# Queries and keys of the first head pair from x times the norm's vector, the root applied behind the products, and zeros on TensorE ahead of them

**Trace summary.** How to read it: one execution, slowest core, us unless ns; L and a number is a source line. 1 busy time by engine, 2 the same in 40 slices (tenths; PEclk the granted TensorE clock), 3 DMA queues, 4 the chain that set the end, 5 groups by cost and what they waited for, 6 DMA issues and landing times.

```text
span 1838.2 us, 30347 instructions; the slowest of 8 cores (1836.3 to 1839.1 us)
## 1 busy us (share of the span) xinstructions
PE 1802.0 (98%) x11128; PEld 885.7 (48%) x11128; DVE 1130.9 (62%) x1627; ACT 842.5 (46%) x1008; POOL 448.5 (24%) x442
## 2 busy tenths in 40 slices
PE   5999999999999999999999999999999999999997
PEld 2666544444444444444466665444444444444443
DVE  5755743336777377567785657333477755765777
ACT  5688862224543044044448888322345412422444
POOL 1000000006433034034630000000354412421445
PEclk9999999999999999999999999999999999999999
DMA  8421212221422222322042221222222222222224
GB/s 218 65 33 27 44 30 35 35 35 18 70 35 41 40 35 31 50 37 35 11 71 32 35 32 31 35 35 35 35 47 38 44 41 32 41 38 41 33 31 183
DMA packets 59904, 84.39 MB, mean 46 GB/s; under 512 B 25568, under 2 KB 29792, under 8 KB 59744
## 3 DMA queue, kind: packets, MB, share of 16 engines
q0 software_dynamic: 33760, 60.40, 21.8%
q1 hardware_dynamic: 26000, 22.06, 4.2%
HBM read 129.44 MB, written 8.39 MB: 75 GB/s over the span
## 4 chain that ended last, share of the span: by engine, by line
PE 93%; DVE 2%; DMA 2%; issue 1%; SPq 1%; ACT 1%; POOL 0%; DVEq 0%; POOLq 0%; ACTq 0%
PE ps L587 52%; PE ps L771 15%; PE ps L642 6%; PE ps L756 6%; PE ps L661 4%; PE ps L727 3%; PE ps L734 3%; PE ps L594 3%; DMA xs<-xt 2%; SPq L509 1%; DVE hs L966 1%; DVE tv L1202 1%; DVE yst L966 0%; PE ps L706 0%; PE ps L577 0%
## 5 line engine op out<-in xcount | busy, mean ns | idle before, releaser
L587 PE MATMUL ps<-hs,ring 128*128 128x512 bf16 x4608 | 1049.6, 380 | 2.2 <-DVE gm L1104 1.6
L587 PEld LDWEIGHTS ps<-hs,ring 128*128 128x128 bf16 x4608 | 447.7, 98 | 535.3 <-issue 8.9
L873 ACT ACTIVATE Pt<-ps 128x1024 bf16<-128x1024 f32 (+1 forms) x320 | 279.3, 895 | 64.9 <-PE ps L642 57.6
L771 PE MATMUL ps<-hid,ring 128*128 128x512 bf16 x1408 | 305.9, 379 | 0.0
L1202 DVE SCALAR_TENSOR_TENSOR tg<-ps,pv,tg 128x1024 f32<-128x1024 f32 (+2 forms) x176 | 225.8, 1283 | 91.9 <-ACT tg L931 82.3
L443 POOL TENSOR_TENSOR hid<-tg,tv 128x1024 bf16<-128x1024 f32 x82 | 193.1, 2354 | 356.5 <-DVE tv L1202 347.8
L1202 DVE SCALAR_TENSOR_TENSOR tv<-ps,pv,tv 128x1024 f32<-128x1024 f32 (+2 forms) x176 | 225.8, 1283 | 69.8 <-ACT tv L931 60.2
L931 ACT ACTIVATE tg<-ps,pv 128x1024 f32<-128x1024 f32 x88 | 106.0, 1204 | 320.4 <-PE ps L587 320.4
L771 PEld LDWEIGHTS ps<-hid,ring 128*128 128x128 bf16 x1408 | 137.4, 98 | 166.5 <-issue 2.0
L931 ACT ACTIVATE tv<-ps,pv 128x1024 f32<-128x1024 f32 x88 | 106.0, 1205 | 183.9 <-PE ps L587 183.9
L642 PE MATMUL ps<-qz,kz 72*128 72x512 bf16 (+3 forms) x640 | 169.9, 346 | 0.4 <-ACT Pt L873 0.4
(11 more groups left out here) (84 smaller groups left out, 1255.6 us busy)
## 6 DMA issues: line engine op xcount, KB each, us to landing
ring<-w_up POOLq DMA_DIRECT2D x88, 256.0 KB, 4.1
ring<-w_in POOLq DMA_DIRECT2D x64, 256.0 KB, 4.9
xs<-xt SPq DMA_DIRECT2D x16, 512.0 KB, 18.1
yt<-yst SPq DMA_DIRECT2D x16, 512.0 KB, 2.7
ring<-w_down POOLq DMA_DIRECT2D x32, 224.0 KB, 4.1
ring<-w_ab POOLq DMA_DIRECT2D x16, 256.0 KB, 4.0
ring<-w_out POOLq DMA_DIRECT2D x16, 256.0 KB, 4.9
ring<-w_down POOLq DMA_DIRECT2D x16, 256.0 KB, 4.4
```

What stands on the lines that cost most here:

```text
L587: ins = t.matmul(bank(b), w[:, kc, :], hs[:, c, kc, :], start=(kc == 0), stop=(kc == 7))
L771: ins = t.matmul(bank(b), w[:, kc, :], hid[:, kc, chunk(c)], start=(kc == 0), stop=(kc == hi - lo - 1))
L873: a.activation(Pt[:, pi, 0:w], ps[:, sl * 1024:sl * 1024 + w], AF.Exp, scale=0.125).then_inc(act.sem, act.mark("E", l, s))
```

**Starting point.**

| | us |
|---|---|
| three executions | 1840.38, 1889.41, 1925.73 |
| the profiled execution | 1840.38 |
| its span, slowest core | 1838.2 on the page, 1836.3 to 1839.1 over the cores |
| TensorE busy | 1802.0 (98%) |
| VectorE busy | 1130.9 (62%) |
| ScalarE busy | 842.5 (46%) |
| GpSimd busy | 448.5 (24%) |

**Computes.**

```python
D_MODEL, BATCH, SEQ, DEPTH = 1024, 8, 2048, 2
HEAD_DIM, ATTN_HEADS, MOBA_BLOCK, MOBA_TOPK = 64, 8, 256, 3

def rms_norm(x, g):
    xf = x.astype(jnp.float32)
    y = xf * lax.rsqrt(jnp.mean(xf * xf, axis=-1, keepdims=True) + RMS_EPS)
    return (y * g.astype(jnp.float32)).astype(x.dtype)

for layer in range(DEPTH):
    h = rms_norm(x, norm_mix_g[layer])
    proj = h @ w_in[layer]                       # (B, S, 4096)
    q, k, v, u, gates = jnp.split(proj, splits, axis=-1)
    y_a = moba_attention(q, k, v) @ w_branch_a[layer]     # own block causal + 3 best past blocks
    y_b = multiscale_pool(u, w_pool[layer], pool_scale[layer]) @ w_branch_b[layer]
    g = jax.nn.sigmoid(gates)
    x = x + (g[:, :, 0] * y_a + g[:, :, 1] * y_b) @ w_out[layer]
    h = rms_norm(x, norm_ffn_g[layer])
    x = x + conv_gated_mlp(h, w_up[layer], conv_w[layer], conv_b[layer], w_down[layer])
return rms_norm(x, norm_final_g)
```

**Change tried.** In layer one, queries and keys of the first pair are computed from x times the norm's vector (VectorE makes rows 0 to 2 of a tile and ScalarE rows 3 to 7; all of tile 0 is VectorE's); the root's inverse, of which ScalarE writes a second copy to SBUF, is multiplied into the products in PSUM, and ScalarE copies them to `qz` and `kz`. The rows of `hs` are then overwritten with the normalised ones for values and the second pair's keys. The squares of tiles 1 to 3 move from ScalarE to GpSimd. Tile 3 is normalised, and its values projected, between the first steps of the attention. Two weight tiles load ahead of x, two after its tile 0. The vector of constants loads in two parts, and x lies in the chip's memory in blocks of a quarter tile. TensorE multiplies 150 times zeros (128x128) before the first product.

```diff
-            w1 = [("v", nxt, 3)] + ks[:3] + us[1]
+            w1 = [("v", 0, 3)] * ((l, m) == (0, 0)) + [("v", nxt, 3)] + ks[:3] + us[1]
...
-    empty = {6: 0, 7: 0}
+    empty = {6: 1, 7: 5} if l == 0 else {6: 0, 7: 0}
...
-    x_d = din("xt", [NCH, 128, 8, 512])
+    x_d = din("xt", [NCH, 4, 128, 2, 512])
...
+            refill(2)
             g.dma_start(out=cb[:, :], in_=cb_d).then_inc(cb_in, lands(cb_in, "cb"))
             pool.wait_ge("x", 0, 3)
-            refill(4)
-            pool.wait_ge("x", 3, 3)
-            refill(RING - 4)
+            refill(2)
             g.dma_start(out=kz[64:72, :, :, :], in_=oh_d).then_inc(oh_in, lands(oh_in, "oh", 0))
+            for c in range(1, NCH):
+                for j in range(4):
+                    if c >= 2:
+                        pool.wait_ge("stat", 0, c - 2)
+                    pool.wait_ge("x", c, j)
+                    g.tensor_tensor(sq[:, c % 2, 2 * j:2 * j + 2, :], xs[:, c, 2 * j:2 * j + 2, :],
+                                    xs[:, c, 2 * j:2 * j + 2, :], ALU.mult).then_inc(pool.sem, pool.mark("sq", 0, c, j))
+                if c == 2:
+                    refill(1)
+            refill(RING - 5)
             g.dma_start(out=wpl[:, :, :, :], in_=w_pool_d).then_inc(wpl_in, lands(wpl_in, "wpl"))
...
-                done = {(l, "q", 0), (l, "k", 0), (l, "v", 0)}
+                done = {(l, "q", 0), (l, "k", 0)} if l == 0 else {(l, "q", 0), (l, "k", 0), (l, "v", 0)}
...
-            s.dma_start(out=pv[:, :], in_=pvec_d).then_inc(pv_in, lands(pv_in, "pv"))
+            s.dma_start(out=pv[:, 0:PV_CW0], in_=pvec_d[:, 0:PV_CW0]).then_inc(pv0_in, lands(pv0_in, "pv first"))
             for c in range(NCH):
                 for j in range(4):
-                    s.dma_start(out=xs[:, c, 2 * j:2 * j + 2, :], in_=x_d[c, :, 2 * j:2 * j + 2, :]).then_inc(
+                    s.dma_start(out=xs[:, c, 2 * j:2 * j + 2, :], in_=x_d[c, j]).then_inc(
                         x_in[c][j], lands(x_in[c][j], "x", c, j))
+            s.dma_start(out=pv[:, PV_CW0:], in_=pvec_d[:, PV_CW0:]).then_inc(pv_in, lands(pv_in, "pv"))
...
+            def first_projections():
+
+                pe.wait_ge("btok zero")
+                for k in range(150):
+                    t.matmul(bank(7, 0, 128), btok[:, :], btok[:, :], start=True, stop=True)
+                for c in range(NCH):
+                    bq = FIRST_BANKS["q", c]
+                    wq, wk = weights(0, "q", 0), weights(0, "k", 0)
+                    claim(bq, "q", 0, 0, c)
+                    claim(bq + 1, "k", 0, 0, c)
+                    for kc in range(8):
+                        pe.wait_ge("xg", c, kc)
+                        ins = t.matmul(bank(bq), wq[:, kc, :], hs[:, c, kc, :], start=(kc == 0), stop=(kc == 7))
+                        if kc == 7:
+                            ins.then_inc(pe.sem, pe.mark("Pq", 0, 0, c))
+                        ins = t.matmul(bank(bq + 1), wk[:, kc, :], hs[:, c, kc, :], start=(kc == 0), stop=(kc == 7))
+                        if kc == 7:
+                            ins.then_inc(pe.sem, pe.mark("Pk", 0, 0, c))
+                    if c == 3:
+                        used(0, "q", 0)
+                        used(0, "k", 0)
+                    stat(0, c)
+                    if c > 0:
+                        bv = FIRST_BANKS["v", c - 1]
+                        w = weights(0, "v", 0)
+                        claim(bv, "v", 0, 0, c - 1)
+                        project_v(w, 0, c - 1, bv, 0, 4).then_inc(pe.sem, pe.mark("Pv", 0, 0, c - 1))
+                        w = weights(0, "k", 1)
+                        claim(bv + 1, "k", 0, 1, c - 1, also=("k other", 0, 1, c - 1))
+                        project(w, 0, c - 1, bv + 1).then_inc(pe.sem, pe.mark("Pk", 0, 1, c - 1))
+
             def mixer(l):
                 n = MIX[l]
                 use = 0
-                for c in range(NCH):
-                    if l == 0 and c < 3:
-                        stat(n, c + 1)
+                if l == 0:
+                    first_projections()
+                for c in range(NCH if l > 0 else 0):
...
+                    if c == 0:
                         stat(n, 3)
-                    if l == 0 and c == 2:
-                        w = weights(l, "k", 1)
-                        for c1 in range(3):
-                            claim(use % 6, "k", l, 1, c1, also=("k other", l, 1, c1))
-                            project(w, n, c1, use % 6).then_inc(pe.sem, pe.mark("Pk", l, 1, c1))
-                            use += 1
-                        use -= 3
...
-            stat(0, 0)
...
-                act.wait_ge("pv")
+                act.wait_ge("pv first")
                 act.wait_ge("stat", n, c)
                 a.activation(bank(b), bank(b), AF.Ln, bias=pv[:, PV_EPS:PV_EPS + 1], scale=1.0 / D).then_inc(
                     act.sem, act.mark("log", n, c))
                 act.wait_ge("log", n, c)
+                if n == 0:
+                    if c >= 2:
+                        act.wait_ge("k scaled", c - 2)
+                    a.activation((tA, tB)[c % 2][:, :], bank(b), AF.Exp, scale=-0.5).then_inc(
+                        act.sem, act.mark("rstd copy", c))
                 a.activation(bank(b), bank(b), AF.Exp, scale=-0.5).then_inc(act.sem, act.mark("rstd", n, c))
 
...
-            def first_squares(c):
+            def first_rows(c, *rows):
+                for kc in rows:
+                    act.wait_ge("x", c, kc // 2)
+                    a.activation(hs[:, c, kc, :], xs[:, c, kc, :], AF.Copy,
+                                 scale=pv[:, GCOL[0] + kc:GCOL[0] + kc + 1]).then_inc(act.sem, act.mark("xg", c, kc))
+
+            def second_keys(c):
+                act.wait_ge("Pk", 0, 1, c)
+                b = FIRST_BANKS["v", c] + 1
+                for h in range(2):
+                    a.activation(kz[0:64, 1, h, chunk(c)], bank(b)[h * 64:(h + 1) * 64, :], AF.Copy).then_inc(
+                        act.sem, act.mark("k other", 0, 1, c))
+
+            def first_evictions():
+
+                act.wait_ge("pv first")
+                a.activation(early[:, :], pv[:, PV_EPS:PV_EPS + 1], AF.Square)
                 for j in range(4):
-                    if c >= 2:
-                        act.wait_ge("stat", 0, c - 2)
-                    act.wait_ge("x", c, j)
-                    a.activation(sq[:, c % 2, 2 * j:2 * j + 2, :], xs[:, c, 2 * j:2 * j + 2, :], AF.Square).then_inc(
-                        act.sem, act.mark("sq", 0, c, j))
+                    act.wait_ge("x", 0, j)
+                    a.activation(sq[:, 0, 2 * j:2 * j + 2, :], xs[:, 0, 2 * j:2 * j + 2, :], AF.Square).then_inc(
+                        act.sem, act.mark("sq", 0, 0, j))
+                for c in range(NCH):
+                    root(0, c)
+                    b = FIRST_BANKS["q", c]
+                    if c < 3:
+                        first_rows(c + 1, 3, 4, 5)
+                    act.wait_ge("q scaled", c)
+                    for h in range(2):
+                        a.activation(qz[0:64, h, chunk(c)], bank(b)[h * 64:(h + 1) * 64, :], AF.Copy).then_inc(
+                            act.sem, act.mark("q" if h else "q half", 0, 0, c))
+                    if c < 3:
+                        first_rows(c + 1, 6, 7)
+                    act.wait_ge("k scaled", c)
+                    for h in range(2):
+                        a.activation(kz[0:64, 0, h, chunk(c)], bank(b + 1)[h * 64:(h + 1) * 64, :], AF.Copy).then_inc(
+                            act.sem, act.mark("k other", 0, 0, c))
+                    if c > 0:
+                        second_keys(c - 1)
 
             def mixer(l):
                 n = MIX[l]
-                for c in range(NCH):
-                    if l == 0 and c < 3:
-                        first_squares(c + 1)
-                        root(0, c + 1)
+                if l == 0:
+                    first_evictions()
+                for c in range(NCH if l > 0 else 0):
...
-            first_squares(0)
-            root(0, 0)
...
+            def first_rows(c, rows):
+                for kc in rows:
+                    dve.wait_ge("x", c, kc // 2)
+                    v.tensor_scalar(hs[:, c, kc, :], xs[:, c, kc, :], pv[:, GCOL[0] + kc:GCOL[0] + kc + 1], None,
+                                    ALU.mult).then_inc(dve.sem, dve.mark("xg", c, kc))
+
+            def first_evictions():
+
+                dve.wait_ge("pv first")
+                first_rows(0, range(8))
+                for c in range(NCH):
+                    b = FIRST_BANKS["q", c]
+                    if c < 3:
+                        first_rows(c + 1, range(3))
+                    dve.wait_ge("rstd copy", c)
+                    for i, kind in enumerate("qk"):
+                        dve.wait_ge("P" + kind, 0, 0, c)
+                        v.tensor_tensor(bank(b + i), bank(b + i), (tA, tB)[c % 2][:, :], ALU.mult).then_inc(
```

(45 more changed lines are left out.)

**Outcome.** The edit cost 0.72% of the run time.

The changed kernel takes 1.0072 times as long as the kernel before, 95% interval 1.0052 to 1.0091: 1853.03 to 1853.82 us where the kernel before takes 1840.02 to 1840.50. The forecast was 1834 us, in 1825 to 1845.

A forecast was written before the change was run, and what follows sets the result against it. GpSimd's squares were to bound the start, then a nearly full TensorE: 8 us saved, less 1.95 us of moved values and about 1 us of collisions, net 5 to 6 us; forecast 1834 us against 1840.38, range 1825 to 1845.

The forecast's parts named there:

- the first stretch: The first 62 us, before the attention runs dense: the change was to act there alone, where TensorE waits.
- The 150 zeros: Small matmuls before the first product: run while TensorE has nothing else, cost nothing, and may hold the clock.
- Tile 0's products: Queries and keys of tile 0, started at 27.01 us before: could run while x lands, with the root moved behind them.
- GpSimd's load: Squares of tiles 1 to 3: twelve at 2.354 us, 28.2 us, ending near 46 to 47 us.
- the forecast's own terms (17 us and 28.2): GpSimd's squares: start at about 17 us, after x's tile 0 and three issues, and twelve products taking 28.2 us.
- a like load, about 10 us a tile: VectorE before the attention: eight rows 5.36 us, two products 1.4, three exits 2.1, three new rows, from about 20 us.
- its way to slower: VectorE and GpSimd hinder each other reading x; delayed masks and evictions stall first attention steps over 8 us: 1843 us.
- GpSimd as the new limit: Before the attention: GpSimd's squares set the pace, first exponential near 54 us instead of near 62, 8 us saved.
- tile 3's sum: Behind the last square, near 46 to 47 us: the sum and the logarithm follow, about 1.3 us.
- collide with the masks of the first steps, about 1 us: First attention steps: tile 3's eight rows, 5.36 us of VectorE, collide with the masks, giving back about 1 us.
- 1.95 us of moved values: Values of tile 3 move into the attention, giving back 1.95 us of TensorE.
- its chain: What TensorE waits for before the change: x landing until 36.07 us, then VectorE's rows.

**Why the prediction was wrong.**

**Where it was right.** The change acts on the first stretch alone, and the loss is under 2%. The 150 zeros cost nothing in the changed kernel: without them it took 1852.21 to 1853.91 us, with them 1853.03 to 1853.82. Tile 0's products did start early, at 15.46 us instead of 27.01. GpSimd's load was forecast as twelve squares of 2.35 us that end at 46 to 47 us, and they ended at 46.37. That is luck: the forecast's own terms (17 us and 28.2) give 45.2, and the squares took 1.90 us each, began at 19.25 and waited for x in between.

**The step that failed: VectorE carries "a like load, about 10 us a tile" beside GpSimd's.** It took the two engines as independent. The main cause of the slowdown is that VectorE's quick rows (x times the norm's vector, `tensor_scalar`, f32 to bf16, 0.48 us alone) are shut out while GpSimd multiplies out of SBUF. The three rows of a tile took 8.90 and 11.89 us beside the squares, and 1.27 us without them. TensorE's products of the next tile, and with them all behind, waited for these rows, 4.66 and 7.42 us. With the same rows in a form that takes 0.74 us each and reads a second operand from PSUM, nothing was held, and the time fell from 1853.82 to 1843.75 us in the profiled executions: 10 of the 13 us (8.3 to 10.1 between any two executions of the two kernels). With the rows only moved to the same place, quick form kept, it was 1853.93 us or more. The prediction did name VectorE and GpSimd hindering each other as its way to slower, but gave it a price of 1843 us and put the loss in the attention's masks; the loss fell on the rows ahead.

The page "SBUF — State Buffer" of the Trainium skill, section "SBUF: two separate sides", says that VectorE and GpSimd share a pair of SBUF ports as an exclusive lock, which a VectorE instruction takes "in a 2-port perf mode, or with two SBUF inputs". By that rule the trace agrees: the rows at 0.48 us were held, those at 0.74 us, with one tensor in SBUF and the other in PSUM, were not; that the quick rows ran in such a mode no run shows directly. The page lets the loser wait for a whole instruction of the other; here one row waited 8.1 us, longer than four squares in a row (7.44 us), so the measured wait is the longer one.

**The second step that failed: GpSimd as the new limit, with the attention's first exponential near 54 us, 8 us earlier than before.** In the run with the slower rows, where nothing was held, it started at 59.80 us on the slowest core, 2.4 us earlier than the 62.19 of before. The squares had ended at 46.12 us, but tile 3's sum, forecast right behind them, started only at 50.86. VectorE paused for only 1.3 us between 24.43 us and 56.60: its load a tile was sized well, but it was the limit, and it began at 24.43 us, behind tile 0's root, and not near 20. That run also pays about 0.8 us a tile for the slower rows; what quick rows would take if nothing held them was not measured.

**The third step that failed: tile 3's rows in the attention "collide with the masks of the first steps, about 1 us".** Even without the hold-up the kernel is about 4 us slower than before, though its first scores come 4.3 us earlier (57.27 against 61.61 us). From the first scores to the second gating product it takes 16.9 us where it took 10.4. In this stretch TensorE waits 2.8 us for ScalarE, which still has six copies of queries and keys ahead of the first exponential, and 2.0 us for VectorE's gating score behind exits and rows of tile 3; the granted clock falls to a mean of 0.57 from 60 to 65 us and 0.75 from 65 to 70. What lies behind the second gating product is 1.4 us longer than before, where 1.95 us of moved values were reckoned. So the sum is 16.9 - 10.4 + 1.4 - 4.3 = 3.6 us, and the slowest cores of the two profiled executions are 3.6 us apart (1842.7 and 1839.1). The early start was paid back in full: copies and rows that ScalarE and VectorE had not done before the attention stood in it.

What in this third loss is the limit was not settled to one wait. With tile 3's rows later the wait for the score went, and the time stayed (1844.01 to 1845.23 us); with the clock held at 1.00 by zeros TensorE was quicker by 1.6 us to the second gating product, and then waited 1.55 us for the gating bias (1845.28 to 1846.64 us). In these two runs, at least, shortening one chain showed the next. Placing tile 3's rows and values ahead of the attention again was not tried.

**What the prediction left out: when the weights land.** It has tile 0's products run while x lands and gives no time for their weights. These were issued ahead of x but reached TensorE at 15.46 us in the changed kernel, while x's first quarter was there at 7.1. There it cost nothing, as VectorE's rows were held until 27.79 us. Without the hold-up it did count. Of the eight cores of that run, the one with its weights at 12.92 us started the products of the last two rows at 16.69 us, 0.2 us behind the first of these rows, and ended at 1840.1 us; the slowest had its weights at 15.30 us, started the same products at 19.42 us, 1.9 us behind the row, and ended at 1842.7 us. Its x also came 1 us later and some of its products ran at half the clock, so the weights' share of the 2.6 us is not known.

**Two slips in its arithmetic.** It adds up to 5 to 6 us saved, and 1834 us is 6.4 below 1840.38. And between x's landing at 36.07 us and VectorE's rows at 39.48 stood a square, its sum and the root, which its chain left out; nothing hung on either.

**What to carry to other kernels.**

Before work is moved to GpSimd, list what VectorE runs at the same time, and look for quick one-input instructions with all operands in SBUF: here each could last as long as four squares of GpSimd (8.1 us instead of 0.48), and the profile counted this as busy. Such an instruction gives itself away by the spread of its times (shortest, median and longest 475, 483 and 8114 ns). A form that is half again as slow (0.74 us) but reads an operand from PSUM was the faster choice. And an earlier start of a dense stage is worth only what the engines that feed it have finished by then: here first scores 4.3 us earlier ended in a kernel 4 us slower.

**What the runs showed that was not expected.**

- A row on VectorE was held for 8.1 us, over four squares on GpSimd (7.44 us) and the load issued before them. Not every pair of squares shut the rows out: among tile 2's one row came through between two squares, ending at 36.62 us on the slowest core, and the square behind it took 2.07 us instead of 1.90; why this one did is open. A hole of 0.60 us between two sets of squares decided, core by core, on 7 us of a row's end. This spread the cores over 1844.8 to 1852.7 us, where before they lay within 2.8 us.
- GpSimd's square of 128x1024, f32 to bf16, took 1.90 us where one tensor is both inputs, and 2.354 us in the product of two different tensors that the kernel before has too.
- In the changed kernel TensorE's granted clock went to half after waits of 3.1 us (work resumed at 15.46 us), 4.7 us (27.15), 7.4 us (46.81) and 2.8 us (69.73). In the run with zeros in the attention's first two waits it stayed at 1.00 from 60 to 80 us.
- Without the hold-up, a core's end follows tile 0's root: on all eight cores the first exponential came 34.9 to 35.6 us behind it, and the end 1782.7 to 1783.8 us behind that.
